# Sums of squares of keys and queries: transposed squares and a VectorE sum in place of products with a ones column

### Which function is being tuned?

```python
def l2_normalize(x):
    return x * lax.rsqrt(jnp.sum(x * x, axis=-1, keepdims=True) + L2_EPS)

# gdn_mixer
    proj = h @ w_in
    qkv, z, b_raw, a_raw = jnp.split(proj, ...)
    qkv = jax.nn.silu(causal_dwconv(qkv, conv_w))
    q, k, v = jnp.split(qkv, [HK, 2 * HK], axis=-1)
    q = l2_normalize(q.reshape(B, S, H, GDN_DK)) * (GDN_DK ** -0.5)
    k = l2_normalize(k.reshape(B, S, H, GDN_DK))
    ...
    o = chunk_gated_delta_rule(q, k, v, g, beta)
```

### Which lines change?

TensorE transposes the four blocks of the squares into the whole of bank 4, and VectorE sums each row of 128 into a column of a new tile `squares`. The bank is free for the next head when VectorE has summed, so from the second head on TensorE waits for the sum of the head before. VectorE makes the sum of head j at the start of its slot j+3 (keys) and in the slots 27 to 31 and behind slot 31 (queries). Reading keys and queries in one go then goes from `squares`. A few buffers behind the new tile lie at other addresses.

```diff
+        rinv_at = place[0]
+        place[0] += 256
...
+        place[0] += (x_at - place[0]) % 512
         h_base = place[0]
...
+        squares = fixed("squares", [P, 2, H, NB], at=rinv_at)
...
         def pe_sum_of(pe, j):
 
             pe.wait_ge(sem("qk_sq"), j + 1)
-            if j == H:
-                pe.wait_ge(sem("small_sum"), 1)
+            if j:
+                pe.wait_ge(sem("sq_summed"), j)
             for b in range(NB):
-                last = nc.tensor.matmul(ps[:, 4, j * NB + b:j * NB + b + 1], sq_ring[j % 2][:, b * P:(b + 1) * P],
-                                        ones[:, 0:1], start=True, stop=True)
+                last = nc.tensor.transpose(ps[:, 4, b * P:(b + 1) * P], sq_ring[j % 2][:, b * P:(b + 1) * P],
+                                           ident[:, :])
             last.then_inc(sem("qk_sum"), 1)
+
+        def dve_sum_of(dve, j):
+            dve.wait_ge(sem("qk_sum"), j + 1)
+            nc.vector.tensor_reduce(squares[:, j // H, j % H, :], ps[:, 4, :].rearrange("p (b k) -> p b k", b=NB), AX_X,
+                                    ALU.add).then_inc(sem("sq_summed"), 1)
...
         def dve_k_sums(dve):
 
-            dve.wait_ge(sem("qk_sum"), H)
-            nc.vector.tensor_scalar(k_r[:, :, :], ps[:, 4, 0:NB * H].rearrange("p (h b) -> p b h", b=NB),
+            dve.wait_ge(sem("sq_summed"), H)
+            nc.vector.tensor_scalar(k_r[:, :, :], squares[:, 0, :, :].rearrange("p h b -> p b h"),
                                     EPS, None, ALU.add).then_inc(sem("small_sum"), 1)
...
         def dve_q_sums(dve):
 
-            dve.wait_ge(sem("qk_sum"), 2 * H)
-            nc.vector.tensor_scalar(q_eps[:, :, :], ps[:, 4, NB * H:2 * NB * H].rearrange("p (h b) -> p b h", b=NB),
+            dve.wait_ge(sem("sq_summed"), 2 * H)
+            nc.vector.tensor_scalar(q_eps[:, :, :], squares[:, 1, :, :].rearrange("p h b -> p b h"),
                                     EPS, P * EPS, ALU.add, ALU.mult).then_inc(sem("q_sums"), 1)
...
             if n == 6:
                 dve_gates_made(dve, ch)
+            if 3 <= n < 11:
+                dve_sum_of(dve, n - 3)
+            if n >= 27:
+                dve_sum_of(dve, n - 19)
             if n == 10:
                 dve_k_sums(dve)
...
         def states_dve(dve, ch):
+            for j in range(13, 16):
+                dve_sum_of(dve, j)
             dve_q_sums(dve)
```

### Where does the old version spend its time?

How to read it: one execution, slowest core, us unless ns; L and a number is a source line. 1 busy time by engine, 2 the same in 40 slices (tenths; PEclk the granted TensorE clock), 3 DMA queues, 4 the chain that set the end, 5 groups by cost and what they waited for, 6 DMA issues and landing times.

```text
span 1396.1 us, 18325 instructions
## 1 busy us (share of the span) xinstructions
PE 1330.0 (95%) x7091; PEld 1094.0 (78%) x7091; DVE 807.1 (58%) x1396; ACT 570.1 (41%) x1085; POOL 124.3 (9%) x142
## 2 busy tenths in 40 slices
PE   3799999999999999999999999999999999999998
PEld 3678887889788878887888875655888888888886
DVE  4877877457466564656565749776463333333335
ACT  3365774455453212221224655587353213222231
POOL 1002020005300000000000002021000000000000
PEclk9899999899999999999999999999999999999999
DMA  9554421110416555555532120000113222321321
GB/s 325 194 181 153 149 91 61 62 61 11 171 61 223 186 175 171 195 187 174 186 130 91 55 61 31 31 31 31 61 61 121 90 91 91 115 96 61 121 91 61
DMA packets 102855, 158.39 MB, mean 113 GB/s; under 512 B 9325, under 2 KB 74106, under 8 KB 102778
## 3 DMA queue, kind: packets, MB, share of 16 engines
q1 hardware_dynamic: 91898, 115.40, 24.9%
q0 software_dynamic: 10880, 41.95, 8.6%
HBM read 155.24 MB, written 2.10 MB: 113 GB/s over the span
## 4 chain that ended last, share of the span: by engine, by line
PE 81%; DVE 9%; ACT 5%; issue 2%; DMA 1%; SPq 0%; POOL 0%; DVEq 0%; POOLq 0%; ACTq 0%
PE ps L398 13%; PE ps L400 13%; PE ps L399 13%; PE ps L2065 4%; PE ps L2067 4%; PE ps L2066 4%; PE ps L756 3%; PE ps L758 3%; PE ps L757 3%; DVE w_lo L382 2%; DVE ada_acc L501 1%; PE ps L520 1%; PE ps L2437 1%; ACT w_hi L376 1%; PE ps L2124 1%
## 5 line engine op out<-in xcount | busy, mean ns | idle before, releaser
L398 PE MATMUL ps<-h_hi,w_hi 128*128 128x512 f32 x872 | 343.6, 394 | 0.4 <-ACT tmp L1038 0.4
L382 DVE TENSOR_TENSOR w_lo<-raw,w_hi 128x1024 fp32r<-128x1024 f32 x172 | 210.1, 1227 | 230.6 <-ACT w_hi L376 229.1
L400 PE MATMUL ps<-h_hi,w_lo 128*128 128x512 f32 x872 | 340.2, 390 | 0.0
L399 PE MATMUL ps<-h_lo,w_hi 128*128 128x512 f32 x872 | 339.9, 390 | 0.0
L376 ACT ACTIVATE w_hi<-raw 128x1024 fp32r<-128x1024 f32 x174 | 182.3, 1050 | 143.5 <-PE ps L2067 138.9
L400 PEld LDWEIGHTS ps<-h_hi,w_lo 128*128 128x128 f32 x872 | 164.1, 188 | 34.7
L398 PEld LDWEIGHTS ps<-h_hi,w_hi 128*128 128x128 f32 x872 | 164.3, 188 | 33.4 <-issue 0.5
L399 PEld LDWEIGHTS ps<-h_lo,w_hi 128*128 128x128 f32 x872 | 164.4, 189 | 33.3
L501 DVE SCALAR_TENSOR_TENSOR ada_acc<-ada_in,c_act,ada_acc 128x512 f32<-128x512 f32 x154 | 115.5, 750 | 4.1
L1929 ACT ACTIVATE g_hi<-tmp 128x512 fp32r<-128x512 f32 x44 | 27.8, 632 | 204.5 <-DVE tmp L1964 204.5
L2065 PE MATMUL ps<-w_hi,g_hi 128*128 128x512 f32 x256 | 100.3, 392 | 3.1 <-DVE w_lo L382 3.1
(11 more groups left out here) (382 smaller groups left out, 2154.6 us busy)
## 6 DMA issues: line engine op xcount, KB each, us to landing
raw<-in_ffn_w_in_dram SPq DMA_DIRECT2D x44, 1024.0 KB, 5.2
ada_in<-in_ada_w_dram POOLq DMA_DIRECT2D x40, 1024.0 KB, 5.5
raw<-in_ffn_w_out_dram SPq DMA_DIRECT2D x20, 1024.0 KB, 5.0
raw<-in_gdn_w_in_dram SPq DMA_DIRECT2D x16, 1024.0 KB, 6.0
ada_in<-in_ada_w_dram SPq DMA_DIRECT2D x4, 1024.0 KB, 9.3
x_t<-in_x_dram SPq DMA_DIRECT2D x2, 2048.0 KB, 9.8
early_slab<-in_ada_w_dram SPq DMA_DIRECT2D x4, 1024.0 KB, 14.1
raw<-in_gdn_w_out_dram SPq DMA_DIRECT2D x4, 1024.0 KB, 4.9
```

The lines of the kernel that those rows point to most:

```text
L382: ops.tensor_tensor(lo, raw_tile(s, kc) if src is None else src, f32(hi), ALU.subtract).then_inc(lo_done, 1)
L398: nc.tensor.matmul(out_, hi[:, k, :], r_hi[:, k, :], start=k == 0, stop=False)
L399: nc.tensor.matmul(out_, hi[:, k, :], r_lo[:, k, :], start=False, stop=False)
L400: last = nc.tensor.matmul(out_, lo[:, k, :], r_hi[:, k, :], start=False, stop=k == kc - 1)
```

### How long did it take before?

| what | value |
|---|---|
| median of 3 runs | 1397.77 us (1396.08 to 1398.7) |
| profiled execution: own time, span | 1397.77 us, 1396.1 us |
| mean granted TensorE clock | 0.985 |
| TensorE products, weight loads busy | 95%, 78% of the span |
| VectorE, ScalarE, GpSimd busy | 58%, 41%, 9% of the span |

### Did it help?

The kernel now needs 0.96% more time.

| what | before | changed |
|---|---|---|
| median of 3 runs | 1397.77 us | 1410.32 us (1409.85 to 1410.86) |
| ratio | | 1.0096 (95% interval 1.0082 to 1.0109) |
| span of the profiled execution | 1396.1 us | 1408.7 us |
| mean granted TensorE clock | 0.985 | 0.981 |
| TensorE products busy, records | 1330.0 us, 7091 | 1327.3 us, 7027 |

The kernel became 12.6 us slower by both measures. Busy time says little: TensorE has 64 records fewer and VectorE 16 more, as the diff has it.

A forecast was written before the change was run, and what follows sets the result against it. TensorE was taken as nearest limit, VectorE a few microseconds behind. Key half about 10.5 us later, query half's 3 us saved and given back, clock 1 to 2 us: about +11 us, 1408.5 us, 8 in 10 within 1401 to 1415.

The forecast's parts named there:

- the price of the work itself: First layer's projection: about 8.5 us less TensorE work over sixteen heads; sixteen VectorE sums of 0.68 us, 11 us, partly idle time.
- the stalls among the keys: Key heads: TensorE waits some 5 us before head 1, 4 us before head 4, about 2 us in two or three slots.
- the clock behind them: After the stalls, a slower TensorE clock may add 1 to 2 us.
- VectorE then waits longer for TensorE's adaLN sum: Behind the delayed key heads, adaLN sums move by as much; VectorE, which waited 2.75 us for them before, waits longer.
- little of the delay absorbed downstream: After the key half, which ends about 10.5 us later, little downstream absorbs the delay.
- the query half gives nothing: Query tiles save 3 us; head 14, before the state products, waits for head 13's sum and gives them back.
- The other side: VectorE catches up, sums always ready, all 8.5 us of TensorE work come off: 1389 us; faster by over 0.2% given 0.08.

### Why was the prediction right?

**The main cause.** All transposed squares go through one PSUM bank, so TensorE can't turn the next head before VectorE has summed the one before, and VectorE, which runs behind, makes each sum only at the start of a later slot. That made the kernel 12.6 us slower. With every second key head in another bank the kernel took 1398.9 us instead of 1410.3; with the wait alone put into the old kernel, and no sums or transposes, it took 1416.2; with the sums alone, 1398.6. The old kernel took 1396.4 us beside these runs. So the wait is enough for the loss, and without it hardly any of the loss is left.

**Right: the price of the work itself.** The prediction counted 0.68 us for a sum and about 8.5 us less TensorE work (by its own rows, 8.7 and 4.1 us for eight heads, it would be 9.2), and held both to be smaller than the wait. A sum took 0.683 us. From head 9 to head 13 the changed kernel gained 0.48 us a head, 7.7 us over sixteen. All sixteen sums put into the old kernel made it only 0.12% slower (1.0012, 1.0001 to 1.0024). They went largely into idle time: behind the key sums VectorE waited 0.93 us for its next tile with the sums, and 3.12 us without them. The Trainium skill, page "TensorE: Matmul & The Clock Gate", section "Part 4: PE-mode transpose", gives about 275 ns for a transpose of 128x128 in one kernel, beside a figure for bfloat16. Here, in float32, the median of one was 273 ns, so the trace agrees.

**Right: the stalls among the keys. Too small: the clock behind them.** The prediction walked VectorE's list slot by slot and found 5 us before head 1, 4 us before head 4 and about 2 us in two or three other slots, 13 to 15 us of stalls and 10.5 us for the key half after what the heads save. The stalls came out at 6.73 us before head 1, 1.74 before head 2, 3.61 before head 4, and 0.36 and 0.96 before heads 5 and 6, 13.4 us in all. In the old kernel TensorE stood idle for 1.8 us in this stretch. So the sum was right, with more of it at the first head and less behind. The key half still came out longer, 14.6 us later from head 0 to head 7 (head 0 was 0.8 us early, head 7 13.8 us late). The term that was too small is the clock. The prediction put 1 to 2 us for it beside the 10.5. Behind the stalls before heads 1, 2 and 4 the granted clock was 0.54 to 0.57 for 4 to 5 us each, and the 24 products behind each took 7.4, 7.2 and 6.9 us instead of 5.6, some 4.8 us together. With 11.6 us more idle time and about 3.4 us saved at seven heads that accounts for 13.0 of the 14.6 us; the rest was not traced. That VectorE then waits longer for TensorE's adaLN sum was foreseen too: it was 9.24 us for the first, 2.75 us before the change. It also waited 1.81 and 1.60 us for two later ones, where before it did not wait.

**Not foreseen: what comes back.** The prediction had little of the delay absorbed downstream. 1.7 us came back before the first query head: the old kernel's own wait at 162.10 us was followed by 16 products in 3.55 us at the lower clock, the same ones in the changed kernel took 2.02 us. So there is some luck in how near the sum came. Its terms add up to 11.5 to 12.5 us, though it says about 11. The clock cost about 3 us more than it put; against that stand this return and the 0.8 us by which head 0 was early, and 12.4 us were left in the state products.

**Right: the query half gives nothing.** It was said that the tiles save 3 us and that head 14, placed ahead of the state products, gives them back while it waits for the sum of head 13 behind the last split. TensorE's delay against the old kernel fell from 12.1 to 9.8 us through the query tiles, a stall of 5.01 us raised it to 14.6, and in the state products it was 12.4. With the query heads back on ones-column products the kernel took 1409.8 us, the same.

**The other side.** The strongest case against was that VectorE's sums are always ready and all 8.5 us come off, 1389 us. With a second bank they were ready among the keys, but the time was 1398.9 us: the key sums were read 1.6 us later, the root on GpSimd with them, and VectorE, itself early by then, stood 4.49 us for an adaLN load that GpSimd issues behind the root. With half of that load issued ahead of the root too, the kernel took 1392.6 us, 0.22% less than before (0.9978, 0.9969 to 0.9986). So two couplings had to go before any saving showed. That the 3.4 us are the transposes' alone is not shown, since the old kernel was not run with the load moved. The stall of 5.0 us before head 14 is still in that kernel. That this stall can be taken out was not tried.

### What carries over to other kernels?

Before a small product is exchanged for a product and a sum on another engine, ask what the buffer between them makes the first engine wait for, and where in its own list the second engine makes the sum: here the sums alone cost 0.12% and the wait alone 1.28%. A second buffer lets the engines drift by a slot and removed about 10 of the 12.6 us. The Trainium skill, page "PSUM — Partial Sum Buffer", section "Summary: rules for kernel authors", says to aim matmuls at another bank, or at least another quadrant, than the one being read. The changed kernel stayed in one bank and waited for the read to end, at 1410.3 us; with the second bank it took 1398.9 us.

When a result then is read a little later, follow who stands behind it in each engine's list; the key sums were read 1.6 us later, and VectorE stood 4.49 us for the load behind the root.

### What was not expected of the hardware?

The stalls cost more than their own length. Behind the idle times of 6.73, 1.74 and 3.61 us the granted clock was 0.54 to 0.57 for 4 to 5 us, and the 24 products behind each took 7.4, 7.2 and 6.9 us instead of 5.6. Behind the 0.96 us before head 6 it stayed at 1.00 (121 to 137 us). Conversely, without VectorE's wait of 4.49 us for the load the kernel was about 6 us faster: TensorE waited 3.0 us less and then made 40 products in 7.3 us instead of 10.2.

A releaser in the profile is an inference. With the wait alone put into the old kernel, the records named ScalarE's square as what ended 5.76 us of idle time before head 1 at 78.45 us. That square was of the next head; the products of head 1 needed the one that had ended at 73.48 us, and VectorE's copy, from 78.15 to 78.30 us.
